# The rope sum of a decoder layer's q, k and v blocks, made by GpSimd instead of VectorE

**Profile.** The page is one execution under the profiler, slowest core; times in us unless marked ns, Lnnn a source line. Parts: engine busy times, 40 slices in busy tenths (PEclk is TensorE's granted clock), DMA queues, the critical chain, the costliest instruction groups (busy, mean ns, idle before and its releaser), DMA issues.

```text
span 787.7 us, 15341 instructions; the slowest of 8 cores (782.0 to 787.7 us)
## 1 busy us (share of the span) xinstructions
PE 745.0 (95%) x4804; PEld 382.4 (49%) x4804; DVE 477.9 (61%) x789; ACT 375.1 (48%) x901; POOL 94.4 (12%) x193
## 2 busy tenths in 40 slices
PE   1689999999999999989999999999999999999998
PEld 1344454454444444446555656665544444444443
DVE  1356667887987888864888676767533223333343
ACT  3566544557998888974555545554211111111000
POOL 2312228010001001100000111112111111100000
PEclk9999999999999999999999999999999999999999
DMA  8745681174445626592314454445833359501983
GB/s 197 193 129 115 163 114 35 21 106 94 72 93 106 107 53 104 91 142 13 55 35 67 66 92 74 81 75 76 134 55 55 54 71 196 106 2 40 325 290 148
DMA packets 72624, 79.68 MB, mean 101 GB/s; under 512 B 47648, under 2 KB 48288, under 8 KB 71904
## 3 DMA queue, kind: packets, MB, share of 16 engines
q0 software_dynamic: 17968, 35.32, 29.9%
q1 hardware_dynamic: 54576, 43.37, 21.4%
HBM read 93.78 MB, written 13.51 MB: 136 GB/s over the span
## 4 chain that ended last, share of the span: by engine, by line
PE 83%; DVE 4%; ACT 4%; issue 3%; DMA 3%; POOL 0%; SPq 0%; DVEq 0%; ACTq 0%; POOLq 0%
PE p_pair L688 27%; PE p_pair L553 24%; PE p_pair L570 10%; PE p_pair L705 7%; PE p_pair L613 7%; PE p_pair L594 2%; DMA s_xbuf<-xin 2%; PE p_pair L653 2%; PE p_pair L643 2%; DMA s_oT<-s_onb 1%; ACT s_qb L823 1%; DVE s_xnb L877 1%; PE p_pair L530 1%; ACT s_xnb L717 1%; ACT s_xnT L727 1%
## 5 line engine op out<-in xcount | busy, mean ns | idle before, releaser
L553 PE MATMUL p_pair<-s_xnT,s_ring 128*128 128x512 bf16 (+2 forms) x1280 | 255.0, 352 | 8.1 <-DVE s_gbuf L930 3.2
L553 PEld LDWEIGHTS p_pair<-s_xnT,s_ring 128*128 128x128 bf16 x1280 | 116.9, 99 | 129.3 <-issue 14.7
L688 PE MATMUL p_pair<-s_xnT,s_ring 128*128 128x512 bf16 x512 | 121.0, 379 | 0.0
L570 PE MATMUL p_pair<-s_wqkv,s_xnT 128*128 128x512 bf16 x416 | 98.1, 379 | 0.0
L844 ACT ACTIVATE s_PT<-p_pair 128x1024 bf16<-128x1024 f32 x66 | 67.5, 1023 | 53.8 <-PE p_pair L594 52.7
L688 PEld LDWEIGHTS p_pair<-s_xnT,s_ring 128*128 128x128 bf16 x512 | 49.6, 98 | 57.1 <-issue 0.5
L613 PE MATMUL p_pair<-s_xnT,s_wza 128*128 128x256 bf16 (+1 forms) x576 | 70.7, 268 | 1.7 <-DVE s_za L1007 1.7
L1223 POOL DMA_DIRECT2D s_ring<-w_g x64 | 33.9, 539 | 316.5 <-PE p_pair L653 119.6
L823 ACT ACTIVATE s_qb<-s_qr,s_rq 128x64 bf16<-128x64 f32 x272 | 68.6, 334 | 0.3 <-ACT s_rq L815 0.3
L570 PEld LDWEIGHTS p_pair<-s_wqkv,s_xnT 128*128 128x128 bf16 x416 | 40.4, 98 | 47.2
L1022 DVE SCALAR_TENSOR_TENSOR s_sgb<-s_sgb,p_pair 128x512 f32<-128x512 f32 x32 | 21.9, 685 | 64.6 <-PE p_pair L688 64.6
(11 more groups left out here) (114 smaller groups left out, 886.6 us busy)
## 6 DMA issues: line engine op xcount, KB each, us to landing
s_ring<-w_g POOLq DMA_DIRECT2D x64, 256.0 KB, 5.4
s_xbuf<-xin SPq DMA_DIRECT2D x18, 512.0 KB, 6.8
s_xo<-xin SPq DMA_DIRECT2D x17, 512.0 KB, 9.0
y<-s_xo SPq DMA_DIRECT2D x34, 256.0 KB, 5.1
s_ring<-w_b POOLq DMA_DIRECT2D x32, 256.0 KB, 6.3
s_wqkv<-w_qkv POOLq DMA_DIRECT2D x6, 512.0 KB, 8.6
s_wza<-w_za POOLq DMA_DIRECT2D x8, 256.0 KB, 7.0
s_wo<-w_o POOLq DMA_DIRECT2D x2, 1024.0 KB, 14.9
```

The source lines that it names most:

```text
L553: ins = e.matmul(o, lhsT=ring[ch % RING][:, kk, :], rhs=xnT[:, kk, c0:c0 + width], start=(kk == 0), stop=(kk == 7))
L570: ins = e.matmul(bank(Q_BANK[t % 4]), lhsT=xnT[:, k, ucol(u)], rhs=wqkv[w % 2][:, k, :], start=(k == 0), stop=(k == 7))
L688: ins = e.matmul(merge_bank(*ev), lhsT=ring[ch % RING][:, k, :], rhs=(xnT, qT, xnT, obT)[ty][:, k, c0:c0 + 512], start=(k == 0), stop=(k = ...
```

**Old kernel.**

- median of 3 runs: 786.94 us (786.94 to 788.09)
- the profiled execution's own time: 788.77 us
- its span, slowest core: 787.7 us (cores: 782.0 to 787.7)
- TensorE (PE) busy: 745.0 us, 95%
- VectorE (DVE) busy: 477.9 us, 61%
- ScalarE (ACT) busy: 375.1 us, 48%
- GpSimd (POOL) busy: 94.4 us, 12%

**Reference program.**

```python
p = jnp.einsum('ntd,de->nte', xn, w_in)
q, k, v, z_a, b, c, hc, z_b, g_a, g_b = jnp.split(p, _split_points(), axis=-1)
q = _rope(_rms_norm(q.reshape(n, t, N_HEADS, HEAD_DIM), q_norm_w), pos)
k = _rope(_rms_norm(k.reshape(n, t, N_KV_HEADS, HEAD_DIM), k_norm_w), pos)
...
def _rope(x, pos):
    ...
    x1, x2 = xf[..., :half], xf[..., half:]
    return jnp.concatenate([x1 * cos - x2 * sin, x2 * cos + x1 * sin], axis=-1)
```

**Patch.** The instruction that adds the two rope products of a block leaves VectorE's program and becomes a function of GpSimd's. Its operands, its waits and its semaphore stay as they are. GpSimd makes the sum of block t-2 at the start of event ("Q", t), ahead of whatever else it does at that event.

```diff
@@ vector_program, event ("Q", t)
-                    n = t - 2
-                    if 0 <= n < NQ:
-                        e.wait_ge(s_rp, n + 1)
-                        if n >= 3:
-                            e.wait_ge(s_qn, n - 2)
-                        pr = products(n)
-                        e.tensor_tensor(out=halves(qr[n % 3][:, 0:n_heads(n) * 64]), in0=halves(pr[:, 0, :]),
-                                        in1=halves(pr[:, 1, :])[:, :, ::-1, :], op=ALU.add).then_inc(s_rs, 1)
@@ gpsimd_program
+            def rope_sum(n):
+
+                e.wait_ge(s_rp, n + 1)
+                if n >= 3:
+                    e.wait_ge(s_qn, n - 2)
+                pr = products(n)
+                e.tensor_tensor(out=halves(qr[n % 3][:, 0:n_heads(n) * 64]), in0=halves(pr[:, 0, :]),
+                                in1=halves(pr[:, 1, :])[:, :, ::-1, :], op=ALU.add).then_inc(s_rs, 1)
@@
             for ev in plan:
+                if ev[0] == "Q" and 0 <= ev[1] - 2 < NQ:
+                    rope_sum(ev[1] - 2)
                 if ev[0] == "W":
                     load_w(ev[1])
```

**Forecast.** The prediction took TensorE to bound the stretch where the change acts. It summed 786.9 us + 4 (stall) + 1 (slower sum) - 0.5 (relief of VectorE) = 791.4 us, with a range of 788.3 to 797.0 us.

**Effect.** Slower: a run takes 0.9% more time than it did.

The changed kernel takes 794.38 us (median of 4 runs, 793.73 to 797.45) against 787.49 us for the kernel before (4 runs, 786.94 to 788.09). The ratio is 1.009, with a 95% interval of 1.0075 to 1.0104, or about 6.9 us more. The profiled execution took 794.13 us, with a span of 793.1 us on core 3, its slowest.

What follows compares the result with a forecast made beforehand.

Steps and rivals of the forecast that it cites:

- An engine that TensorE hardly waits for: VectorE, at all blocks: losing about 31 us of sums returns one or two us at most, counted as 0.5 us.
- the rival by which the slower sums cost TensorE time at every block: At every block, slower GpSimd sums and SBUF contention cost time; with stores spread, time stays near 794 us; no chance given.
- The products start about 10 us later, plus 1 us for the slower sum: Block 5's products on VectorE, before at 127.08 us, wait for block 3's sum behind the stores; slower GpSimd sum adds 1 us.
- That group had 6.1 us of slack: TensorE group at 135.46 us, its bank released by the gate done at 129.36 us; about 10 - 6.1 = 4 us stall.
- 5 us for this stall: TensorE standing still at the group at 135.46 us: about 4 us, plus about 1 us for the slower GpSimd sum.

Runs made afterwards that it cites:

- the kernel with stores spread and ScalarE relieved: Changed kernel with the 32 stores spread over eight q events and the last three query blocks' scaling on VectorE instead of ScalarE: 789.89 us, ratio 1.0029.

**Why the forecast of 791.4 us was right in cause and direction, and short in size.**

**The main cause.** The forecast had this cause: the change put arithmetic that VectorE waits for behind 32 small stores in GpSimd's queue. The stores are issued back to back for 15.8 us. VectorE idled 8.30 us for the sum behind them, and TensorE, the busy engine, then waited 2.42 us for a gate that VectorE made late. With GpSimd making only the sums of the 18 key and value blocks, the kernel took 1.0061 times the time before; with the same sums and the stores spread by fours over eight events, 0.999 times. In the full change, spreading the stores brought the ratio from 1.009 to 1.0043, so the block is about half of the loss there. What is left arises at the end of the query blocks, below.

**"An engine that TensorE hardly waits for": right.** The forecast gave the relief of VectorE 0.5 us of gain, two at most. Where the stores did not block, TensorE went from its first to its last q, k, v group in 215.0 us (105.4 to 320.4 us, with GpSimd making the query sums alone), against 216.2 us before (108.2 to 324.4); the other cores agree within 0.2 us. That is about 1.2 us gained, out of the 23.2 us that the query sums had taken on VectorE. It also refutes the rival by which the slower sums cost TensorE time at every block. At two places they did cost it time, as told below.

**"The products start about 10 us later, plus 1 us for the slower sum": too long.** Measured from the first store, the products of block 5 came 7.94 us behind it before (127.08 - 119.14) and 16.66 us after (130.81 - 114.15), so 8.7 us later. The end of the gate moved by 9.2 us (from 10.22 to 19.43 us behind the first store). The extra microsecond for the sum was not there: the small sum takes 746 ns against 416, and the stores of the kernel before end at 134.94 us, so that the sum behind them would be done before 136 us and not at 137. The half microsecond between 8.7 and 9.2 is contention: VectorE's operation just ahead of the gate took 1.23 us while GpSimd was adding, and 0.75 us before:

```profile
128.01 0.75 DVE L921 SCALAR_TENSOR_TENSOR s_ybuf<-s_ubuf,s_convw,s_ybuf 128x512 f32<-128x512 f32 x1
```

**"That group had 6.1 us of slack": nearly right.** The stores also began earlier against TensorE, since the key block that they store was ready earlier, and that gave 0.8 us more: 9.2 - 6.1 - 0.8 = 2.3 us, measured 2.42. The forecast had 5 us for this stall, about twice what came.

**What the sum left out: the clock.** Of the 6.9 us, the direct stall is only 2.4. On the slowest core the granted clock fell behind it, to a mean of 0.96 over 115 to 160 us, or 0.04 x 45 = 1.8 us; 8 matmuls took 3.55 us instead of 1.89. Five of the eight cores of this execution lost clock there. It fell again behind the 2.15 us wait at 336 us, on all eight cores; on the slowest 48 matmuls took 12.21 us instead of 10.52. In the kernel before, the wait at that place was 1.84 to 1.90 us and the clock stayed at 1.00 on every core. The forecast priced a stall at its own length; here an idle time of a little over 2 us cost up to 1.7 us more. That the sum came within 3 us of the measured time is in part luck: the stall was put at about twice its size, and this made up in part for the lowered clock and for the end of the query blocks, which the sum did not have. The Trainium skill, page "TensorE: Matmul & The Clock Gate", Part 1, gives the clock gate two states, 1.2 and 2.4 GHz; the trace agrees, in that 8 matmuls cost 3.55 us, near twice 1.89, where the clock was low.

**The end of the q blocks: a small gain turned into a loss.** The gate behind the last query block comes after ScalarE's last scalings; with the last three of these on VectorE the wait was 0.5 us. The wait grew from 1.84 to 2.15 us because this chain starts later. TensorE's matmuls resumed 15.87 us after the last q group began in the kernel before (338.80 - 322.93) and 16.13 us in the changed one (338.08 - 321.95). VectorE's operation L952, with two SBUF inputs, ran while GpSimd made a sum (321.38 to 322.64 us) and took 1.25 us instead of 0.29. The changed kernel's line, then that of the kernel before:

```profile
321.54 1.25 DVE L952 TENSOR_TENSOR s_obT<-s_ybuf,s_gbuf 128x128 bf16<-128x128 f32 x1 [0.17 <-DVE s_ybuf L939]
...
323.17 0.29 DVE L952 TENSOR_TENSOR s_obT<-s_ybuf,s_gbuf 128x128 bf16<-128x128 f32 x1 [0.17 <-DVE s_ybuf L939]
```

The next operation of VectorE, which ScalarE waits for, so came 0.27 us later against TensorE, and ScalarE went from there to the gate almost without a gap. This wait is 2.15 to 2.27 us on every core of the profiled executions with the query sums on GpSimd (the full change, the same with the stores spread, the query sums alone), and 1.84 to 1.90 us on every core of those with the query sums on VectorE. With the query sums alone on GpSimd the cores part by their clock. The three that kept it took 254.8 to 254.9 us from the first q, k, v group to the first scores, less than the 255.2 to 255.6 us before, and the four that lost it twice, behind this wait and again some 17 us later behind one of 1.3 us, took 258.0 to 258.3 us. Behind the wait the 48 matmuls took 10.52 us on a core that kept its clock and 12.21 us on one that lost it.

**What stays open.** With the stores spread, the full change still takes 0.43% more, the query part alone 0.13%, the key and value part alone nothing (0.999). Why the two parts together cost more than their sum is not settled. The profiled executions show no third cost: from the first q, k, v group to the first scores the cores take the same times in the full change with stores spread as with the query sums alone, to 0.2 us, if they lost clock as often. But all eight lost it in the first, six of them twice, and five in the second, four of them twice. Whether that is the change or chance was not isolated. On the slowest core of the changed kernel TensorE also waited 4.4 us for the last transposes of q before the first scores, and 5.1 us on one core of the kernel with stores spread and ScalarE relieved, on the others mostly not at all. Its hardware DMA queue took 24.0% of the DMA engines' span instead of 21.4% for the same bytes; it was 23.9% in the kernel with the 5.1 us wait, but 22.4% with the stores spread alone, 21.8% with only the query sums on GpSimd and 21.7% with only the key and value sums. Whether the full change makes these transfers slower, or they vary by themselves, was not isolated.

**What to carry to other kernels.**

Before work that another engine waits for goes to an engine "with time to spare", read that engine's timeline in order, not its busy share: GpSimd was 12% busy, but one stretch of its queue was 15.8 us of stores without a gap. If such a block can be spread, spread it first: the move of the 18 small sums then cost nothing here, the full move still 0.43%. It gains little where the relieved engine was not the limit. Look also at what the relieved engine runs beside the moved work: here two of its operations, stretched by 0.5 and 1.0 us, lay on the way to the gate that TensorE waited for. Price a stall of TensorE above its length where its clock can fall behind it, by up to 1.7 us each in these traces.

**What the runs showed of the hardware that was not expected.**

**VectorE's operations with two SBUF inputs stretch while GpSimd adds.** Lines of VectorE between 100 and 335 us, in the changed kernel:

```profile
L921 DVE SCALAR_TENSOR_TENSOR s_ybuf<-s_ubuf,s_convw,s_ybuf 128x512 f32<-128x512 f32 x18 | 17.4, 964 | 0.6
L952 DVE TENSOR_TENSOR s_obT<-s_ybuf,s_gbuf 128x512 bf16<-128x512 f32 x18 | 15.7, 870 | 0.7 <-DVE s_ybuf L939 0.7
...
L939 DVE TENSOR_TENSOR s_ybuf<-s_ybuf,p_pair 128x512 f32<-128x512 f32 x18 | 12.2, 678 | 0.0
```

The same lines in the kernel before:

```profile
L921 DVE SCALAR_TENSOR_TENSOR s_ybuf<-s_ubuf,s_convw,s_ybuf 128x512 f32<-128x512 f32 x19 | 14.2, 747 | 0.7
L952 DVE TENSOR_TENSOR s_obT<-s_ybuf,s_gbuf 128x512 bf16<-128x512 f32 x19 | 13.0, 685 | 0.7 <-DVE s_ybuf L939 0.7
...
L939 DVE TENSOR_TENSOR s_ybuf<-s_ybuf,p_pair 128x512 f32<-128x512 f32 x19 | 12.9, 681 | 0.1
```

L921 and L952 read two tensors from SBUF and rose from 747 to 964 ns and from 685 to 870 ns on average; the longest L921 took 1582 ns, against 753 before. L939 reads one of its tensors from PSUM (TensorE's accumulator memory) and did not change. A cast with one SBUF input rose too, from 294 to 910 ns on average of two executions. In all, the stretched operations took 12.6 us more, against 30.7 us of sums that had left VectorE. Most of this cost TensorE nothing, since VectorE was not its limit. But 0.5 of the 2.42 us stall and the 0.3 us by which the wait at 336 us grew come from it. The Trainium skill, page "GPSIMD Engine Reference", section "1. Specifications", says that GpSimd shares its SBUF interfaces with VectorE and contends with VectorE's instructions that have two SBUF inputs; the trace agrees with the numbers above.

**Cores with the same wait differ in the clock.** Behind waits of 2.23 and 2.27 us one core kept full clock and one did not, in the same execution. As the time is that of the slowest core, such a drop on any core can set the time. Behind the 2.42 to 2.50 us stall of the changed kernel five of eight cores lost clock, and three kept it.
